# The w2 loads of an expert sweep are issued from ScalarE instead of SyncE

### What is the reference?

```python
SEQ = 512; D_MODEL = 1024; DEPTH = 2; N_EXPERTS = 64; TOP_K = 2; D_EXPERT = 256

for layer in range(DEPTH):
    x = x + mixer(rms_norm(x, ...), ...)              # layer 0: S5 and RG-LRU, layer 1: latent attention
    x = x + hierarchical_moe(rms_norm(x, ffn_norm[layer]), ..., w1[layer], w3[layer], w2[layer])

# hierarchical_moe: each of 512 tokens goes to 2 of 64 experts, weighted by its gates
def expert_block(args):
    xb, e = args                                      # w1[e], w3[e]: 1024 x 256, w2[e]: 256 x 1024, float32
    return (jax.nn.silu(xb @ w1[e]) * (xb @ w3[e])) @ w2[e]
```

### What was edited?

ScalarE issues the w2 loads of pair p+3 behind its copy of pair p's down rows (`yout`), for pairs 0 to 28. SyncE issues only the w1 and w3 loads there, without its wait for s_dn. The first three pairs' w2 loads stay with SyncE. ScalarE's loop is unrolled to six pairs per turn, since the slot (p mod 3) and the buffer (p mod 2) are fixed in the code.

```diff
-            def two(i, first, last):
-                for j in range(2):
-                    p = 2 * i + j
-                    gate(p, j, first)
-                    if not (last and j == 1):
-                        xt(p + 1, (j + 1) % 2, first and j == 0)
-                    yout(p, j, first)
-            two(0, True, False)
-            with S.Fori(1, NPAIR // 2 - 1) as i:
-                two(i, False, False)
+            def pair(p, n, first=False):
+                gate(p, n % 2, first)
+                xt(p + 1, (n + 1) % 2, first and n == 0)
+                yout(p, n % 2, first)
+                for g in range(2):
+                    down_weights_load(S, 2 * (n % SLOTS) + g, l, 2 * (p + SLOTS) + g, s_w2[n % SLOTS])
+
+            for n in range(2):
+                pair(n, n, True)
+            with S.Fori(0, 4) as i:
+                for n in range(2, 8):
+                    pair(6 * i + n, n)
+            for n in range(NPAIR - 6, NPAIR - SLOTS):
+                pair(n, n)
+            gate(NPAIR - 3, 1, False)
+            xt(NPAIR - 2, 0, False)
+            yout(NPAIR - 3, 1, False)
...
-        def down_weights_load(b, w, e, s):
+        def down_weights_load(eng, b, w, e, s):
 
             src = a["moe_w2"][w][bass.ds(e, 1), :, :].rearrange("a (p k) f -> p (a k f)", k=FC)
-            nc.sync.dma_start(w2[b], src).then_inc(s, 16)
+            eng.dma_start(w2[b], src).then_inc(s, 16)
...
                 for g in range(2):
                     up_weights_load(2 * slot + g, l, 2 * p + g, s_w13[slot])
-                SP.wait_ge(ml["s_dn"][l], p - SLOTS + 1)
-                SP.sem_inc(s_gate, 1)
-                for g in range(2):
-                    down_weights_load(2 * slot + g, l, 2 * p + g, s_w2[slot])
```

More of the change, by code:

```diff
@@ L1651, in moe_sync @@
             for g in range(2):
-                down_weights_load(4 + g, l, 4 + g, s_w2[2])
+                down_weights_load(SP, 4 + g, l, 4 + g, s_w2[2])
             SP.wait_ge(s_hst, 64 * l + 16 * TC)
@@ L1664, in first_pair @@
             for g in range(2):
-                down_weights_load(2 * j + g, l, 2 * j + g, s_w2[j])
+                down_weights_load(nc.sync, 2 * j + g, l, 2 * j + g, s_w2[j])
         s_gate = sem("s_gate")
@@ L1772, in extra_sync @@
                             up_weights_load(g, l, e, ml["s_ow"][l])
-                            down_weights_load(g, l, e, ml["s_ow"][l])
+                            down_weights_load(SP, g, l, e, ml["s_ow"][l])
                         SP.wait_ge(ml["s_oys"][l], 32 * (i + 1))
@@ L1852, in _ @@
             for g in range(2):
-                down_weights_load(2 + g, 1, 2 + g, s_w2[1])
+                down_weights_load(sp, 2 + g, 1, 2 + g, s_w2[1])
             moe_sync(1)
```

### Where does the old version spend its time?

One profiled execution on the slowest core, in us unless ns is written; L12 is line 12 of the kernel. 1 busy time (PEld: TensorE's weight loads), 2 busy tenths in 40 slices (PEclk: granted clock), 3 DMA queues, 4 the chain that ended last, 5 costly groups with the idle time before them and its releaser, 6 DMA issues.

```text
span 1628.1 us, 19431 instructions
## 1 busy us (share of the span) xinstructions
PE 1352.6 (83%) x6152; PEld 635.0 (39%) x6152; DVE 471.4 (29%) x928; ACT 294.7 (18%) x580; POOL 316.6 (19%) x427
## 2 busy tenths in 40 slices
PE   5988995997878787878789899977988787877886
PEld 4555453332323232323454576453333232322332
DVE  6997135111111111111614454152111111111114
ACT  3245111110101010100234543111111010010100
POOL 6313001222222222212000000002332222222120
PEclk8999996999999999998889899988999999999989
DMA  6513714999999999997420302266999999999996
GB/s 212 201 58 142 312 77 153 397 380 401 403 404 399 403 409 403 415 385 292 172 110 1 117 1 93 114 266 263 397 401 399 395 403 396 411 403 403 393 381 242
DMA packets 83524, 472.37 MB, mean 290 GB/s; under 512 B 13971, under 2 KB 16195, under 8 KB 32913
## 3 DMA queue, kind: packets, MB, share of 16 engines
q1 hardware_dynamic: 69792, 445.25, 69.1%
q0 software_dynamic: 11952, 20.14, 3.8%
q10 hardware_dynamic: 1728, 6.29, 1.0%
HBM read 454.59 MB, written 27.39 MB: 296 GB/s over the span
## 4 chain that ended last, share of the span: by engine, by line
PE 46%; SPq 31%; DVE 10%; issue 6%; DMA 5%; ACT 2%; DVEq 0%; POOL 0%; POOLq 0%; ACTq 0%
SPq L1628 20%; PE ps L1423 13%; SPq L1633 11%; PE ps L1443 6%; DMA ring<-in_moe_w 4%; PE ps L441 3%; PE ps L892 2%; PE ps L874 2%; PE ps L315 2%; PE ps L896 2%; PE ps L390 2%; PE ps L430 2%; PE ps L1413 2%; PE ps L927 2%; PE ps L925 1%
## 5 line engine op out<-in xcount | busy, mean ns | idle before, releaser
L1423 PE MATMUL ps<-ring,region_b 128*64 128x512 f32 x1408 | 345.1, 646 | 80.2 <-issue 54.5
L1423 PEld LDWEIGHTS ps<-ring,region_b 128*64 128x64 f32 x1408 | 117.0, 149 | 305.7 <-issue 268.6
L1560 DVE TENSOR_TENSOR extra<-extra,ps 128x256 f32<-128x256 f32 x64 | 26.9, 421 | 605.7 <-ACT extra L1498 575.2
L1423 PE MATMUL ps<-wbuf,region_b 128*64 128x512 f32 x320 | 161.8, 664 | 45.4 <-DMA region_a<-in_moe_w 29.8
L1443 PE MATMUL ps<-ring,extra 128*64 128x512 f32 x704 | 160.8, 598 | 34.2 <-DVE extra L1566 32.5
L1423 PE MATMUL ps<-region_a,region_b 128*64 128x512 f32 x320 | 162.0, 665 | 0.0
L1367 POOL DMA_INDIRECT region_b<-hrow,icol x120 | 111.2, 927 | 147.9 <-issue 147.9
L1379 POOL DMA_INDIRECT ytok<-extra,icol x120 | 105.6, 880 | 154.0 <-issue 154.0
L1498 ACT ACTIVATE extra<-ps 128x256 f32<-128x256 f32 x64 | 24.6, 384 | 589.5 <-PE ps L1423 581.6
L1573 DVE COPY extra<-ps 128x512 f32<-128x512 f32 x64 | 44.2, 691 | 241.3 <-PE ps L1443 241.3
L1423 PEld LDWEIGHTS ps<-wbuf,region_b 128*64 128x64 f32 x320 | 47.2, 152 | 154.4 <-issue 142.6
(11 more groups left out here) (308 smaller groups left out, 1601.9 us busy)
## 6 DMA issues: line engine op xcount, KB each, us to landing
ring<-in_moe_w SPq DMA_DIRECT2D x264, 1024.0 KB
wbuf<-in_moe_w SPq DMA_DIRECT2D x80, 1024.0 KB
region_a<-in_moe_w SPq DMA_DIRECT2D x40, 1024.0 KB
ytok<-ring SPq DMA_DIRECT2D x8, 1024.0 KB, 10.2
wbuf<-in_ev_w_in SPq DMA_DIRECT2D x3, 2048.0 KB, 17.8
wbuf<-in_ev_w_out SPq DMA_DIRECT2D x2, 2048.0 KB, 14.4
hrow<-region_a ACTq DMA_DIRECT2D x8, 512.0 KB, 10.7
region_a<-ytok SPq DMA_DIRECT2D x8, 512.0 KB, 5.4
```

What stands on the lines that cost most here:

```text
L1423: last = TE.matmul(ps[CAP * g:CAP * (g + 1), 2 + j, :], xtr[j][:, k, CAP * g:CAP * (g + 1)], up_weights(2 * slot + g, k), start=k == 0, st ...
```

### How long did it take before?

| what | value |
| --- | --- |
| time, median of 3 runs | 1632.45 us (1629.57 to 1632.89) |
| the profiled execution's own time | 1629.92 us |
| its span | 1628.1 us |
| PE busy | 1352.6 us, 83% |
| ACT busy | 294.7 us, 18% |
| queue q1 (SyncE's): share of 16 DMA engines | 445.25 MB, 69.1% |
| queue q10 (ScalarE's) | 6.29 MB, 1.0% |
| queue q0 (GpSimd's) | 20.14 MB, 3.8% |
| chain of waits, SPq L1628 (w1, w3 issues) | 20% |
| chain of waits, SPq L1633 (w2 issues) | 11% |
| GB/s in 40 slices | about 400 in slices 10 to 17 and 29 to 39 |

### What did the forecast say?

The prediction took weight transfers to bound the sweeps. Later arrival of pair 30's w1/w3, up to 10.5 us a layer and 21 us in all, was halved to about 10: 1632.45 + 10 = 1642 us, range 1625 to 1656 us.

### Did it help?

Run time went up by 1.6%.

The changed kernel takes 1657.97 us (median of 4 runs, 1656.49 to 1660.05) against 1632.3 us before (median of 4 runs here): 25.7 us longer, a ratio of 1.016 with a 95% interval of 1.0144 to 1.0176. It is slower by 1.6%, well clear of the noise.

The account below looks back on a forecast made before the run.

Parts of the forecast that it names:

- What bounds the sweep: In the sweeps, transfers of the weights bind, not their issue; SyncE's queue is only pushed back, so moving issues frees nothing.
- A side figure: In the sweeps, a pair's six loads, 6.29 MB at 399 GB/s and a DMA share of 1.02, take 15.8 us.
- ScalarE has room for the issues: Between its copy and the next Silu, ScalarE idles about 6.3 us, which holds two issues of 0.83 or even 4.54 us.
- The order of arrival costs time: At each sweep's end, w2 runs ahead, so pair 30's w1/w3 land up to 10.5 us later a layer, 21 us in all.
- the halving: At the sweeps' ends, 21 us cut to about 10, for a DMA share already fallen and sharing perhaps not even.
- The strongest way to the other side: In stretches at 400 GB/s, two queues keep engines fuller, gaining 1.5%, 14 us: 1618 us; faster by over 0.2% given 0.22.

### Why was the prediction right in direction and wrong in size?

**What bounds the sweep: right.** The prediction took the transfers of the weights as the bound, and the 31% of the chain of waits that SyncE's issues had as push-back from full transfer engines. In the changed kernel that share fell to 1%, and DMA transfers took 36% of the chain; the rate in the sweep stayed near 400 GB/s (403, 399 and 402 in three stretches of 100 us, against 404, 403 and 408). Freeing SyncE gained nothing. A side figure was a little small: a pair takes 16.6 us in this part of the sweep, not 15.8, in part because GpSimd's gathers and scatters use the same engines (6.5 MB beside 154.1 MB of weights from 340 to 740 us). It doesn't enter the sum.

**ScalarE has room for the issues: right.** Two issues take 0.85 us, and 10 us of idle time follow them in the middle of the sweep.

**The order of arrival costs time: right, and it is the main cause.** With w2 on a queue of its own, w2 of pairs not yet due is moved while TensorE waits for w1 and w3. The kernel became 25.7 us slower, and the two sweeps of the profiled execution account for 21.1 us of it. Its trace shows the overtaking: in the middle of layer 0's sweep the w2 loads of a pair, issued 6 us behind its w1 and w3, had landed 19.5 us ahead of them. Two more kernels bear it out. With the w2 loads of the last three pairs alone put back behind their own w1 and w3 on SyncE, and all others left with ScalarE, the kernel took 1638.4 us against 1632.2: three quarters of the loss were gone. With every load on SyncE as before and only the last loads of each sweep issued as w2 of pairs 30 and 31 first, w1 and w3 after them, it took 1653.5 us. There TensorE waited 14.3 us ahead of pair 30 while the engines were fully busy; a part of that loss can be a gap that the same edit makes, since w1 and w3 of pair 30 are issued 19 us later and the DMA share falls to 0.78 for 15 us (3.4 us of transfers, by an estimate). Done in one layer alone this edit cost 11.3 us.

**The size: the step that failed is the halving.** The prediction worked out 4.2 MB at 399 GB/s, 10.5 us a layer and 21 us in all, and then took half, since "the DMA share had already fallen near the end, and the sharing may not be even". Neither was a discount. The sweeps grew by 11.8 and 9.3 us, the full 21.1. In the kernel before, the share was still 1.01 up to 745 us in layer 0 and fell only as w1 and w3 of pair 30 finished landing (750.2). And the lateness isn't made among the last loads, where the prediction looked for it: from pair 7 on every pair is 9 to 15 us late, because w2 of later pairs has already landed in the place of w1 and w3, and this only has to be carried to the end. Pair 7 was 10.3 us late, which is 4.1 MB at 401 GB/s, about the w2 loads of two pairs. The sharing, too, was even: while both queues had work, ScalarE's moved 2.07 MB and SyncE's 1.90 MB in 10.5 us. The Trainium skill says, in DMA: Bandwidth & Descriptors, section Queues, rings and completion order, that each transfer engine takes its queues in turn, packet by packet. The trace agrees with the two near equal figures (271 and 262 packets). The sum with the full 21 us would have been 1653 us, 5 us short of the measured time instead of 16.

**The rest: not foreseen.** The stretch between the sweeps was 7.2 us longer in the profiled execution, 4.3 of it in the attention, where the granted clock stayed at 0.50 for some 19 us (before: some 9 us). The prediction had no term for it, and together with the halving it put the time above the range. It can't be called an effect of a later start. The kernel with the w2 loads of the last three pairs put back reached that stretch 0.6 us earlier than the kernel before and still took 5.3 us longer in it; the one with w2 ahead of w1 and w3 everywhere reached it 11 us later and took 2.9 us longer. The kernel before has only one profile, of an execution of 1629.92 us, 2.3 us below its median, and may be the favourable one. What of the 25.7 us is a lasting effect of this kind stays open; the sweeps leave 4.6 us for it.

**The strongest way to the other side: didn't happen.** The prediction's rival was that two queues keep the engines fuller and gain 14 us. They did not; the share was 1.01 to 1.02 in the three stretches of the sweep with one queue and with two. The same page of the Trainium skill, in the section Issuing engines are not separate DMA queues, holds that starting transfers from several engines saves only the time of starting them. The rates above agree.

### What carries over to other kernels?

When transfers bound a stage, one queue is also a schedule: it delivers in the order of need. Before a part of the loads goes to a second queue, ask which of them would then be served early, and what has to wait in its place. Lateness that arises anywhere in a prefetched sweep counts only if it is still there at the last pair: putting back the w2 loads of 3 of 29 pairs won back 19.6 of 25.7 us. And an issuing engine that leads the chain of waits may only be feeling the push-back of full transfer engines.

### What was not expected of the hardware?

- The push-back of an issue went with the load of its own queue, not with how full the engines were. With all six loads of a pair on SyncE, four issues took 12.49 us; with two of the six on ScalarE, four issues on SyncE took 3.58 us and two on ScalarE 0.85 us. The DMA share was above 1.00 in both kernels.
- The attention stretch, whose instructions are the same in all six kernels, took 328.3, 335.6, 333.6, 334.1, 333.7 and 331.3 us with its routing in their profiled executions. The granted clock stayed at 0.50 from the first attention matmuls on for some 9, 19, 19, 19, 16 and 9 us, and the attention part took 85.3, 89.6, 89.7, 89.7, 88.2 and 85.4 us in the same order. So the clock goes with most of the difference in four kernels, but not with the last one's 2.9 us. No run here shows what sets that length.
